# Seven gather slots while the mixers run, x loaded into the mixed rows, and another checkpoint for each request

### What does this kernel compute?

```python
proj = h @ w_in                                     # split for the three mixers
mix  = concat(y_ssd, y_fox, y_mlp)
x    = x + g1 * (mix @ w_out)
h2   = rms_norm(x) * (1 + sc2) + sh2
top_s, top_i = top_k(h2 @ wq . keys, 16)            # two halves per head, then the best 16 of 256 sums
ue, ve = u_tab[eidx], v_tab[eidx]                   # 128 experts for each row
act  = gelu(sum(ue * h2))
x    = x + g2 * sum((gates * act) * ve)
```

### What does the change do?

The ring of the mixing stage gets a seventh slot, whose memory is that of the buffers `xn` and `xt`. `x` is no longer loaded a tile ahead into `xt`: it is loaded into `mix` itself once TensorE has transposed the second half of the mixed rows, and the gated product goes through `E` before it is added. Requests are issued singly: at checkpoint `b` GpSimd asks for gathers `2b+5` and `2b+6` instead of `2b+6` and `2b+7`, whose slots are those that TensorE frees at the same checkpoint. The number of batches in each tile stays (8 in tile 1, 14 in each other). The ring is widened to eight slots from gather 238 on instead of 232. The gate row moves to another buffer and is loaded later, and the first tile's loads stand first in the queue of the stage.

```diff
-RING, LATE_RING = 6, 8
+RING, LATE_RING = 7, 8
-        ring = sb("ring", [P, RING, 2 * DM])
+        ring = sb("ring", [P, RING - 1, 2 * DM])
-        xn = sb("xn", [P, DM])
-        gate_row = xn
+        seventh = sb("seventh", [P, 2 * DM])
+        xt, xn = seventh[:, 0:DM], seventh[:, DM:2 * DM]
+        gate_row = h2Tm[:, :, :].rearrange("p k n -> p (k n)")
...
-        CP_SEGS = lambda n: (1, 3, 5, 7, 9, 11, 13, 15) if n == 1 else (0, 1, 2, 3, 4, 5, 7, 8, 9, 11, 12, 13, 14, 15)
+        SINGLE, DOUBLE = (0, 1, 2, 3, 4, 5, 7, 8, 9, 11, 12, 13, 14, 15), (5, 8)
+        def batches(n, seg):
+            if n == 1:
+                return seg % 2
+            if n == 2:
+                return seg in SINGLE
+            return seg in SINGLE
-        WIDER = BATCH * (B_MIXED + 8)
+        WIDER = 14 * ((BATCH * (B_MIXED + 8) + 13) // 14)
...
+                def x_again(n):
+                    sp.wait_ge(sem("mixT_mm"), 2 * n + 2)
+                    sp.dma_start(mix[:, :], a["x_prompt"][(n - 1) * P:n * P, :]).then_inc(sem("x_again"), 16)
...
                     for seg in range(NSEG):
+                        if seg == 1 and n > 1:
+                            x_again(n - 1)
                         if seg == 2:
                             if n > 1:
                                 x_out(n - 1)
-                                sp.dma_start(xt[:, :], a["x_prompt"][rows, :]).then_inc(sem("x_again"), 16)
...
                 def cp(b):
                     for n in MID:
                         if b == M_START[n] - 2:
                             power(ssum[:, :], ss2m[:, :], DM, "m_sq", n, "m_rs")
-                    gathered(b + AHEAD)
+                    for at in range(RING + BATCH * (b - 1), RING + BATCH * b) if b else ():
+                        gathered(at)
...
                     for c in range(2):
-                        ins = dve.tensor_tensor(mix[:, 512 * c:512 * c + 512], bank[3 + c][:, :], g1row[:, 0, 512 * c:512 * c + 512], ALU.mult)
+                        ins = dve.tensor_tensor(E[:, 512 * c:512 * c + 512], bank[3 + c][:, :], g1row[:, 0, 512 * c:512 * c + 512], ALU.mult)
                     then(ins)
-                    dve.tensor_tensor(mix[:, :], mix[:, :], xt[:, :], ALU.add).then_inc(sem("xmid_ready"), 1)
+                    dve.tensor_tensor(mix[:, :], mix[:, :], E[:, :], ALU.add).then_inc(sem("xmid_ready"), 1)
```

More of the change, by code:

```diff
@@ L336, in build @@
             wout = sw("wout", [P, KD, DM])
-            mix, xt = sw("mix", [P, DM]), sw("xt", [P, DM])
+            mix = sw("mix", [P, DM])
             xc, zs, um, xtok = sw("xc", [P, NB, P]), sw("zs", [P, SI]), sw("um", [P, 512]), sw("xtok", [P, 640])
@@ L1396, in build @@
         NSEG = 16
-        CP_SEGS = lambda n: (1, 3, 5, 7, 9, 11, 13, 15) if n == 1 else (0, 1, 2, 3, 4, 5, 7, 8, 9, 11, 12, 13, 14, 15)
-        B_OF = lambda n: 8 + 14 * (n - 2) if n > 1 else 0
+        SINGLE, DOUBLE = (0, 1, 2, 3, 4, 5, 7, 8, 9, 11, 12, 13, 14, 15), (5, 8)
[5 more added lines that the diff above has]
+            return seg in SINGLE
+        B_OF = lambda n: sum(batches(m, seg) for m in range(1, n) for seg in range(NSEG))
         B_MIXED = B_OF(NT + 1) + 2
@@ L1401, in build @@
         where = lambda b: (0, b) if b < NSLOT // 4 else (1 + (b - NSLOT // 4) // (NSLOT // 2), (b - NSLOT // 4) % (NSLOT // 2))
-        AHEAD = RING // BATCH
-        WIDER = BATCH * (B_MIXED + 8)
+        WIDER = 14 * ((BATCH * (B_MIXED + 8) + 13) // 14)
         WIDE = tuple(range(RING, LATE_RING)) + tuple((WIDER + i) % RING for i in range(RING))
@@ L1409, in build @@
         FREED = lambda at: at + 1 if at < WIDER else at + 1 + RING - LATE_RING
-        slot = lambda at: ring[:, SLOT(at), :] if SLOT(at) < RING else more[:, SLOT(at) - RING, :]
+        COL = lambda at: at % LATE_RING
+        slot = lambda at: ring[:, SLOT(at), :] if SLOT(at) < RING - 1 else seventh[:, :] if SLOT(at) < RING else more[:, SLOT(at) - RING, :]
         HIST = lambda n: n - 1
@@ L1505, in cp @@
                             sp.dma_start(h2d[n], yout[:, :]).then_inc(sem("m_h2_stored"), 16)
+                    if b == M_START[MID[-1]] + M_STEPS:
+                        sp.wait_ge(sem("m_s_mm"), PAIRS * len(MID))
+                        sp.dma_start(gate_row, gp_d[:, :]).then_inc(sem("gate_in"), 16)
                     n, j = where(b)
@@ L1518, in cp @@
                             sp.dma_start(o["yp"][(n - 2) * P:(n - 1) * P, :], yout[:, :]).then_inc(sem("y_stored"), 16)
+                tile_in(1)
                 sp.dma_start(eidxs[0][:, 0:NSLOT // 2], eidx_d[:, :]).then_inc(sem("route_in"), 16)
@@ L1522, in _ @@
                 h2p_in(0, range(2))
-                tile_in(1)
-                sp.dma_start(xt[:, :], a["x_prompt"][0:P, :]).then_inc(sem("x_again"), 16)
                 sp.dma_start(wout[:, :, :], a["w_out"].rearrange("(k p) n -> p k n", p=P)).then_inc(sem("w_out"), 16)
-                sp.dma_start(gate_row[:, :], gp_d[:, :]).then_inc(sem("gate_in"), 16)
                 for n in range(1, NT + 1):
@@ L1542, in _ @@
                             tile_in(n + 1)
-                        if seg in CP_SEGS(n):
+                        for _ in range(batches(n, seg)):
                             cp(b)
@@ L1550, in _ @@
                 sp.dma_start(o["conv_p"], xbc[:, :, 0:3]).then_inc(sem("state_stored"), 16)
+                x_again(NT)
                 for b in range(B_MIXED - 2, B_MIXED):
@@ L1578, in power, with gathered @@
                     pool.tensor_tensor(out, out, mhalf[0:out.shape[0], 0:out.shape[1]], ALU.pow).then_inc(sem(done), 1)
[L1580 to L1594, removed]
-                        pool.sem_inc(sem("pool_fence"), 1)
-                        pool.indirect_dma_start(slot(at), None, a["uv"], bass.IndirectOffsetOnAxis(eidxs[n % 2][:, k:k + 1], 0)).then_inc(sem(f"landed{SLOT(at)}"), 16)
+                def gathered(at):
+                    n = 0 if at < BEFORE(1) else 1 + (at - BEFORE(1)) // NSLOT
+                    k = at - BEFORE(n)
+                    if k == 0:
+                        if n == 0:
+                            pool.wait_ge(sem("route_in"), 32)
+                        elif n < LATE:
+                            pool.wait_ge(sem("m_routed"), n)
+                        else:
+                            pool.wait_ge(sem("routed"), n - LATE + 1)
+                        pool.sem_inc(sem("pool_fence"), 1)
+                    pool.wait_ge(sem("slot_free"), FREED(at))
+                    if at == WIDER:
+                        pool.wait_ge(sem("xm_in"), 16 * LATE + 32)
+                    pool.sem_inc(sem("pool_fence"), 1)
+                    pool.indirect_dma_start(slot(at), None, a["uv"], bass.IndirectOffsetOnAxis(eidxs[n % 2][:, k:k + 1], 0)).then_inc(sem(f"landed{SLOT(at)}"), 16)
                 def cp(b):
@@ L1601, in cp @@
                             power(ssum[:, :], ss2m[:, :], DM, "m_sq", n, "m_rs")
-                    gathered(b + AHEAD)
-                for b in range(AHEAD):
-                    gathered(b)
+                    for at in range(RING + BATCH * (b - 1), RING + BATCH * b) if b else ():
+                        gathered(at)
+                for at in range(RING):
+                    gathered(at)
                 for n in range(1, NT + 1):
@@ L1614, in _ @@
                             power(yr[:, :], ysum[:, :], SI, "y_sq", n + 1, "y_rstd")
-                        if seg in CP_SEGS(n):
+                        for _ in range(batches(n, seg)):
                             cp(b)
                             b += 1
-                for b in range(B_MIXED - 2 + AHEAD, NBATCH):
-                    gathered(b)
+                for at in range(RING + BATCH * (B_MIXED - 3), NBATCH * BATCH):
+                    gathered(at)
             @block.tensor
@@ L1637, in peer @@
                             bk = SUM_BANK(n) + (c if n else 0)
-                            mm = pe.matmul(bank[bk][at, :], dg[:, SLOT(sl), :], slot(sl)[:, DM + 512 * c:DM + 512 * c + 512],
+                            mm = pe.matmul(bank[bk][at, :], dg[:, COL(sl), :], slot(sl)[:, DM + 512 * c:DM + 512 * c + 512],
                                            start=(k < GROUPS(n)), stop=(k >= SLOTS(n) - GROUPS(n)), tile_position=(0, at.start))
@@ L1880, in peer @@
                     act.wait_ge(sem("dots"), b + 1)
-                    sl = SLOT(BEFORE(n) + ks[0])
+                    sl = COL(BEFORE(n) + ks[0])
                     own.mark(act.activation(ge[:, sl:sl + BATCH], dots[:, sl:sl + BATCH], ACT.Gelu_apprx_tanh))
@@ L1884, in peer @@
                     for k in ks:
-                        at = SLOT(BEFORE(n) + k)
+                        at = COL(BEFORE(n) + k)
                         ins = act.activation(wt[:, at:at + 1], ge[:, at:at + 1], ACT.Copy, scale=gates[:, k:k + 1])
@@ L2070, in dotted @@
                         u = slot(at)[:, 0:DM]
```

(2 more changed lines are left out.)

### What did one profiled run look like?

One profiled execution on the slowest core, in us unless ns is written; L12 is line 12 of the kernel. 1 busy time (PEld: TensorE's weight loads), 2 busy tenths in 40 slices (PEclk: granted clock), 3 DMA queues, 4 the chain that ended last, 5 costly groups with the idle time before them and its releaser, 6 DMA issues.

```text
span 3741.7 us, 34345 instructions
## 1 busy us (share of the span) xinstructions
PE 2237.8 (60%) x11119; PEld 925.6 (25%) x11119; DVE 2217.1 (59%) x5415; ACT 1101.8 (29%) x3443; POOL 1359.6 (36%) x1192
## 2 busy tenths in 40 slices
PE   5889994666668776245465456446445645654333
PEld 3477752443534343011110111011011101101000
DVE  1311404696796655359668657856865875686444
ACT  1121213434334443132322332232233223223222
POOL 0000002323223332344444544544444454445553
PEclk7799995777876777557576567566656655765555
DMA  8434218868877878999999999999999999999998
GB/s 315 144 118 135 71 43 303 323 255 314 319 288 293 330 290 287 401 423 388 385 423 423 423 424 420 415 421 422 417 419 420 420 417 417 423 415 416 424 423 359
DMA packets 231028, 1287.85 MB, mean 344 GB/s; under 512 B 39360, under 2 KB 48512, under 8 KB 90560
## 3 DMA queue, kind: packets, MB, share of 16 engines
q0 software_dynamic: 156672, 1140.92, 74.8%
q1 hardware_dynamic: 74176, 144.74, 11.2%
HBM read 1252.98 MB, written 32.59 MB: 344 GB/s over the span
## 4 chain that ended last, share of the span: by engine, by line
DMA 41%; PE 15%; DVE 13%; issue 5%; POOL 5%; ACT 5%; SPq 0%; POOLq 0%; ACTq 0%; DVEq 0%
DMA more<-in_uv,eidx 23%; DMA ring<-in_uv,eidx 16%; PE bank L1638 7%; DVE ring L2071 4%; PE bank L1719 3%; DVE more L2071 3%; POOL ring L1596 2%; POOL more L1596 2%; ACT dg L1891 2%; ACT wt L1886 2%; PE bank L1812 1%; PE bank L1672 1%; DMA kh<-wk_d 1%; DMA h2p<-h2d 1%; PE bank L1769 1%
## 5 line engine op out<-in xcount | busy, mean ns | idle before, releaser
L1596 POOL DMA_INDIRECT ring<-in_uv,eidx x874 | 1040.4, 1190 | 1571.8 <-PE bank L1638 1333.2
L2071 DVE CUSTOM_DVE_ANT_0 ring<-ring,h2p 128x1024 f32<-128x1024 f32 x874 | 1061.9, 1223 | 726.1 <-DMA ring<-in_uv,eidx 688.5
L1638 PE MATMUL bank<-ring,dg 128*32 128x512 f32 x3496 | 716.7, 906 | 945.2 <-ACT dg L1891 932.9
L1882 ACT ACTIVATE ge<-dots 128x2 f32<-128x2 f32 x544 | 110.6, 203 | 1936.8 <-DVE dots L2071 1936.3
L1638 PEld LDWEIGHTS bank<-ring,dg 128*32 128x32 f32 x3496 | 82.5, 129 | 1458.8 <-ACT dg L1891 1413.6
L1596 POOL DMA_INDIRECT more<-in_uv,eidx x214 | 262.2, 1225 | 278.7 <-PE bank L1638 238.5
L2071 DVE CUSTOM_DVE_ANT_0 more<-more,h2p 128x1024 f32<-128x1024 f32 x214 | 260.2, 1222 | 158.4 <-DMA more<-in_uv,eidx 157.6
L1638 PE MATMUL bank<-more,dg 128*32 128x512 f32 x856 | 184.6, 950 | 283.2 <-ACT dg L1891 283.2
L1832 PE MATMUL bank<-wk,h2T 128*128 128x512 f32 x384 | 317.1, 929 | 0.0
L1891 ACT ACTIVATE dg<-four,wt 128x32 f32<-128x32 f32 x1088 | 290.0, 313 | 17.8
L1886 ACT ACTIVATE wt<-ge,gp 128x1 f32<-128x1 f32 x1088 | 261.0, 287 | 17.8
(11 more groups left out here) (502 smaller groups left out, 2822.7 us busy)
## 6 DMA issues: line engine op xcount, KB each, us to landing
wout<-in_w_ada SPq DMA_DIRECT2D x10, 2048.0 KB, 11.6
kh<-wk_d SPq DMA_DIRECT2D x32, 512.0 KB, 6.6
ring<-in_uv,eidx POOLq DMA_INDIRECT x874, 12.4
win<-in_w_in SPq DMA_DIRECT2D x1, 10288.0 KB, 35.4
wout<-in_w_out SPq DMA_DIRECT2D x2, 4096.0 KB, 20.9
wqp<-in_wqT SPq DMA_DIRECT2D x16, 512.0 KB, 4.2
wk_d<-wkp SPq DMA_DIRECT2D x16, 512.0 KB, 2.9
wk<-wk_d SPq DMA_DIRECT2D x16, 512.0 KB, 36.8
```

The source lines that it names most:

```text
L1596: pool.indirect_dma_start(slot(at), None, a["uv"], bass.IndirectOffsetOnAxis(eidxs[n % 2][:, k:k + 1], 0)).then_inc(sem(f"landed{SLOT(at)} ...
L1638: mm = pe.matmul(bank[bk][at, :], dg[:, SLOT(sl), :], slot(sl)[:, DM + 512 * c:DM + 512 * c + 512], start=(k < GROUPS(n)), stop=(k >= SLOT ...
L1882: own.mark(act.activation(ge[:, sl:sl + BATCH], dots[:, sl:sl + BATCH], ACT.Gelu_apprx_tanh))
L2071: ins = dve.tensor_tensor_reduce(u, u, h2p[:, g, :], 1.0, 0.0, ALU.mult, ALU.add, dots[:, SLOT(at):SLOT(at) + 1])
```

### How long did it take before?

| what | before |
|---|---|
| median of three executions | 3735.01 us |
| profiled execution: time / span | 3743.4 / 3741.7 us |
| PE, PEld busy | 2237.8, 925.6 us |
| DVE, ACT, POOL busy | 2217.1, 1101.8, 1359.6 us |
| gathers' DMA queue | 1140.92 MB, 74.8% of the 16 engines' span |
| chain that ended last | DMA 41%, PE 15%, DVE 13% |

### Did it help?

Run time went down by 1.5%.

The changed kernel takes 3676.64 us (median of three executions, 3671.88 to 3685.19) against 3735.01 us. The ratio is 0.9853 with a 95% interval of 0.9826 to 0.988, so about 55 us faster. Measured once more beside the last experiment it is 3679.36 us and 0.9845 (0.9824 to 0.9866).

A forecast was written before the change was run, and what follows sets the result against it. The prediction took mixing to be bound by a chain of small PE and DVE steps with late gathers, not by transfers, and the stage after it by gathers alone. 40 + 15 - 5 = 50 us saved gave 3685 us, range 3640 to 3728 us.

The forecast's parts named there:

- The place: Only the mixing stage, some 900 us, changes; the 872 gathers left after it keep their time, so the gain shows in full.
- Landings, 40 us: Mixing stage: seven slots remove most of VectorE's 86.5 us of waits for gather landings; 40 us of it counted as saved.
- Roots, 15 us: Mixing stage: GpSimd's reciprocal roots come sooner, worth perhaps half of VectorE's 41 us of waits; 15 us counted as saved.
- The load of x, 5 us against: Mixing tiles: x, loaded late during the W_out matmuls and a batch, sometimes comes too late; 5 us taken off the gain.
- the sum of 50 us: Whole kernel: landings 40 plus roots 15 minus late x 5 gives 50 us saved, so 3685 us.

The follow-up runs named there:

- the last experiment: Changed kernel with the old queue order and the old request checkpoint put back, leaving the seventh slot and late load of x: 3694.77 us, ratio 0.9886.

### Why was the prediction right, and which terms were off?

The main cause of the outcome is the seventh gather slot. Alone, with the old order of the loads and the old checkpoint for the requests (the one before the checkpoint that frees the slot), it made the kernel 43 us faster (ratio 0.9886; 39 us by the medians, 3694.77 against 3733.45 us); taken out of the changed kernel, it cost 31 us (ratio 0.9932 against 0.9849; 30 us by the medians, 3706.89 against 3676.64 us). The whole change brought about 56 us.

**The place.** The forecast said that only the mixing stage gains, and that the stage of gathers behind it keeps its time, so that the gain shows in full. That held: from the last tile's mixed rows to the end the kernel took 2243.6 us before and 2245.6 us after, with the DMA engines at a share of 1.00 in both.

**Landings, 40 us.** The forecast said that the first gather of each batch is asked for a checkpoint earlier, that most of VectorE's 86.5 us of waits for landings goes, and that about 40 us of it shortens the chain. With the slot alone these waits fell to 35.1 us, and the 40 us lie between the 43 us of the slot alone and the 31 us that taking it out cost. Where it acts was not foreseen: nearly all in the last four tiles (5 to 8), 421.9 to 379.9 us with the slot alone. There 34 us of waits went (61.4 to 27.4 us) and more time than that, 42 us; PE was busy 21 us less (310.9 to 289.9 us) at a mean granted clock of 0.80 instead of 0.75, and the forecast had no term for the clock. In tiles 2 to 4, where VectorE also routes the next rows, 20 us of these waits went (27.2 to 7.6 us) and only 2.6 us of time (405.3 to 402.7, no more than other runs differ there), as VectorE waited longer for the routing (its waits for the `h2` rows and for ScalarE's scores rose from 27.8 to 38.8 us). So it is partly luck that the size of 40 us came out: the waits that went in tiles 2 to 4 gave next to nothing, and those in the last four gave more than their own length.

In the complete change the landings are still waited for 64.4 us, against what the forecast said. In the last four tiles they are 61.4 us before, 27.4 us with the slot alone and 44.6 us with everything: VectorE, no longer held up by the roots, waits for the next gather. Landings and roots must be read as one sum there: 61.4 + 16.7 + 8.9 = 87.0 us before, 53.0 us with the slot alone, 44.6 us after. That sum falls by 42.4 us, and the four tiles got 46.1 us shorter.

**Roots, 15 us.** The forecast took half of 41 us of waits for GpSimd's reciprocal roots, and after the overlap 15 us. The waits for the mixers' roots did go to zero, but the term was too large. With the requests of the changed kernel put back to the old checkpoint the kernel took 3687.82 us, some 9 us more, and the interval of that ratio (0.9846 to 0.99) reaches the changed kernel's 0.9849, so the cost may be nothing. The old order of the loads with the new checkpoint (3691.67 us) and with the old one (3694.77 us) differ by 3 us. Much of what a root gave was waited for at the next landing, and the routing's own root `ssum`, waited for 1.1 us before, took 8.2 us of VectorE's time after. The two terms were also not independent. With six slots the last four tiles took 408.6 us with the new checkpoint and 418.7 us with the old one (both with the new order of the loads, the first also with the late load of x); with seven slots they took 375 to 381 us with either.

**The load of x, 5 us against.** The term was not there: x lands 8.2 us after its issue in the median, during the W_out matmuls, and no engine waited for it.

**The step that failed** is the sum's silence on the order of the first loads. The diff moves the first tile's four loads to the head of the queue, and the sum gave that no term. Before, these rows were asked for behind the h2 rows and at the time of the first gathers; VectorE waited 37.8 us for them, after 17.3 us. Putting these loads first, as the only edit to the kernel before, made it 8 us faster (ratio 0.9979, 0.9967 to 0.9992), and putting the old order back into the changed kernel cost about 15 us (3691.67 us). The Trainium skill's "DMA: Bandwidth & Descriptors", section "Issuing engines are not separate DMA queues", says that transfers asked for by different engines share the same 16 DMA engines and interleave. The trace agrees: the same 384 KB landed 19.5 us after its issue when it was asked for 1.3 us after the first gather, and 3.7 us after it when it stood first.

So the sum of 50 us came near the measured 56 us of the ratios (58 us by the medians, 3735.01 - 3676.64) partly by offset: the missed term of 8 to 15 us and the charge of 5 us that was not due make the sum too small, and roots at least some 6 us too large make up a part of that.

### What carries over to other kernels?

Where a shared ring of buffers feeds several stages, look at the chain inside each stage: here a share of 0.82 of the DMA engines beside landings on the chain went with too few requests in flight, and one more buffer shortened the four tiles in which it was so by 42 us. Where another chain ran beside it, as the routing in tiles 2 to 4, it brought next to nothing. The Trainium skill's "Perfetto Trace Analysis", section "Optimization Strategy", reads a gap that keeps repeating on the engine that should be saturated as a possible lack of buffers. Here the transfers paused in this way while VectorE waited for landings, and one more slot raised their share in the last four tiles to 0.90 and took 34 us of 61.4 us of these waits away. Give each moved line of a diff a term of its own, a reordered load queue too, and sum the waits of one engine that follow each other before halving any of them, since the time saved at one can be waited for at the next.

### What did the runs show of the hardware?

The clock joined in. For the same matmuls in the last four tiles PE was busy 310.9 us at a mean granted clock of 0.75 before, 305.0 us at 0.76 with the new checkpoint and six slots, and 287.5 us at 0.81 in the changed kernel. PE stood without a matmul for 111 us of that stretch before and for 89 us after, and the granted clock stood more often at the upper of its two levels, 2.4 GHz. All kernels with seven slots have 0.78 to 0.82 there, those with six 0.75 to 0.76. So a part of what a removed wait gave back came as shorter matmuls: one half of W_out (16 matmuls) took 9.25 us in a stretch with a mean clock of 0.75 and 6.87 us at 1.00. How much of the slot's gain is clock and how much is waiting was not separated by a run.

Gathers of 8 KB for each of 128 partitions ran at 414 to 415 GB/s for a millisecond on end, and the stage of gathers alone kept its length within about 5 us over all the runs (2241.9 to 2247.1 us), whatever the mixing stage before it did.
